# One of four final output tiles is made by ScalarE and GpSimd in place of VectorE

## What was changed

The root and the inverse of tile 1 are made as before, but VectorE then leaves tile 1. ScalarE multiplies the tile by the inverse (a Copy with a scale per partition) into the buffer that is stored, after the root of tile 1 and ahead of its sum of squares of tile 2. GpSimd multiplies that buffer in place by `final_g`. The stores go in the order 0, 2, 1, 3, all from SyncE.

```diff
-            for t in range(TT):
-                sp.wait_ge(s("final_rows"), t + 1)
+            for t in (0, 2, 1, 3):
+                if t == 1:
+                    sp.wait_ge(s("pool_final"), 1)
+                else:
+                    sp.wait_ge(s("final_rows"), (0, 2, 3).index(t) + 1)
                 sp.dma_start(out_rows[t], y_got[t][0]).then_inc(s(f"stored{t}"), 16)
...
             fetch(1, y_dram[:, :])
 
+            pool.wait_ge(s("rooted"), 1)
+            nc.gpsimd.tensor_tensor(y_got[1][0], y_got[1][0], final_row, MUL).then_inc(s("pool_final"), 1)
+
...
                                      bias=eps_col[:, :]).then_inc(s("root3"), 1)
+                if t == 1:
+                    act.wait_ge(s("inverse3"), 1)
+                    nc.scalar.activation(y_got[1][0], m_rows[:, 1, :], ACT.Copy,
+                                         scale=stat[:, 7, 1:2]).then_inc(s("rooted"), 1)
...
             def final_of(t):
                 dve.wait_ge(s("root3"), t + 1)
+                if t == 1:
+                    V.reciprocal(stat[:, 7, t:t + 1], stat[:, 6, t:t + 1]).then_inc(s("inverse3"), 1)
+                    return
                 link(V.reciprocal(stat[:, 7, t:t + 1], stat[:, 6, t:t + 1]))
```

## What the kernel has to compute

```python
def rmsnorm(x, g):
    xf = x.astype(jnp.float32)
    y = xf * lax.rsqrt(jnp.mean(xf * xf, axis=-1, keepdims=True) + EPS)
    return (y * g.astype(jnp.float32)).astype(x.dtype)

...
    for e in range(N_EXPERTS):
        hid = jax.nn.silu(t @ w1[e]) * (t @ w3[e])
        out = out + gate[:, e:e + 1] * (hid @ w2[e])
...
        x = x + hier_moe(h, ...)
    return rmsnorm(x, final_g)
```

## Baseline

| quantity | value |
|---|---|
| median of 3 runs | 815.78 us (814.85 to 817.33) |
| profiled execution, own time | 815.79 us |
| its span | 814.3 us |
| mean granted TensorE clock | 0.976 |
| TensorE busy | 768.3 us (94%) |
| VectorE busy | 568.8 us (70%) |
| ScalarE busy | 450.6 us (55%) |
| GpSimd busy | 42.6 us (5%) |
| last matmul ends | 791.4 us after the span's start |
| last VectorE instruction ends | 811.1 us |

### Its profile

How to read it: one execution, slowest core, us unless ns; L and a number is a source line. 1 busy time by engine, 2 the same in 40 slices (tenths; PEclk the granted TensorE clock), 3 DMA queues, 4 the chain that set the end, 5 groups by cost and what they waited for, 6 DMA issues and landing times.

```text
span 814.3 us, 9753 instructions
## 1 busy us (share of the span) xinstructions
PE 768.3 (94%) x3515; PEld 641.0 (79%) x3515; DVE 568.8 (70%) x677; ACT 450.6 (55%) x536; POOL 42.6 (5%) x77
## 2 busy tenths in 40 slices
PE   5999999999999999999999959999999999999970
PEld 4888888888888888888888859788888888888850
DVE  5617475235479747497355575999999999999965
ACT  6421344223356244666123453788888888888842
POOL 1100100000000000000000004000000000000021
PEclk9999999999999999999999979999999999999985
DMA  9723899533331432314326107999999999999845
GB/s 338 236 65 104 284 361 320 197 104 104 103 104 52 130 103 95 113 52 156 103 78 238 47 10 308 378 408 416 414 420 416 417 411 414 418 413 390 338 155 207
DMA packets 51122, 191.71 MB, mean 235 GB/s; under 512 B 3464, under 2 KB 6144, under 8 KB 42640
## 3 DMA queue, kind: packets, MB, share of 16 engines
q1 hardware_dynamic: 43120, 148.65, 48.4%
q0 software_dynamic: 7808, 42.56, 14.3%
q10 hardware_dynamic: 160, 0.05, 0.0%
HBM read 176.56 MB, written 30.41 MB: 254 GB/s over the span
## 4 chain that ended last, share of the span: by engine, by line
PE 93%; DVE 3%; DMA 2%; ACT 1%; issue 1%; ACTq 0%; POOL 0%; POOLq 0%; DVEq 0%
PE ps L1285 29%; PE ps L1287 29%; PE ps L1286 29%; PE ps L1448 2%; PE ps L1439 1%; PE ps L1440 1%; PE ps L1456 1%; DVE w_lo L840 1%; DMA raw<-expert_rows,pos_i 1%; DMA rows<-in_lru_lambda_dram 1%; PE ps L1291 1%; DVE m L1264 0%; ACTq L270 0%; ACT w_hi L509 0%; ACT y_hi L702 0%
## 5 line engine op out<-in xcount | busy, mean ns | idle before, releaser
L840 DVE TENSOR_TENSOR w_lo<-raw,w_hi 128x1024 fp32r<-128x1024 f32 (+1 forms) x275 | 328.3, 1219 | 181.9 <-ACT w_hi L509 174.8
L509 ACT ACTIVATE w_hi<-raw 128x1024 fp32r<-128x1024 f32 (+1 forms) x275 | 287.9, 1059 | 225.1 <-PE ps L1287 222.3
L1285 PE MATMUL ps<-w_hi,h_hi 128*128 128x512 f32 x448 | 178.6, 399 | 2.0 <-DVE h_lo L1164 1.4
L1287 PE MATMUL ps<-w_hi,h_lo 128*128 128x512 f32 x448 | 175.8, 392 | 0.0
L1286 PE MATMUL ps<-w_lo,h_hi 128*128 128x512 f32 x448 | 175.6, 392 | 0.0
L1285 PE MATMUL ps<-h_hi,w_hi 128*128 128x512 f32 x448 | 174.5, 389 | 1.0 <-DVE h_lo L887 1.0
L1286 PE MATMUL ps<-h_lo,w_hi 128*128 128x512 f32 x448 | 174.3, 389 | 0.0
L1287 PE MATMUL ps<-h_hi,w_lo 128*128 128x512 f32 x448 | 174.3, 389 | 0.0
L1285 PEld LDWEIGHTS ps<-w_hi,h_hi 128*128 128x128 f32 x448 | 84.9, 189 | 19.0 <-DVE h_lo L1164 1.6
L1287 PEld LDWEIGHTS ps<-w_hi,h_lo 128*128 128x128 f32 x448 | 84.8, 189 | 18.2
L1285 PEld LDWEIGHTS ps<-h_hi,w_hi 128*128 128x128 f32 x448 | 84.1, 188 | 18.9 <-issue 1.2
(11 more groups left out here) (223 smaller groups left out, 560.4 us busy)
## 6 DMA issues: line engine op xcount, KB each, us to landing
raw<-in_moe_w_dram SPq DMA_DIRECT2D x96, 1024.0 KB, 8.0
raw<-in_w_in_dram SPq DMA_DIRECT2D x28, 1024.0 KB, 5.2
expert_rows<-tc POOLq DMA_DIRECT2D x15, 512.0 KB, 7.8
td<-spread_rows POOLq DMA_DIRECT2D x14, 512.0 KB, 8.2
raw<-in_w_b_out_dram SPq DMA_DIRECT2D x4, 1024.0 KB, 5.0
raw<-in_w_o_dram SPq DMA_DIRECT2D x4, 1024.0 KB, 5.1
m<-in_x_dram SPq DMA_DIRECT2D x4, 512.0 KB, 5.3
raw<-in_w_a_out_dram SPq DMA_DIRECT2D x2, 1024.0 KB, 24.7
```

Source lines behind the costliest of these rows:

```text
L509: nc.scalar.activation(w_hi[:, dst_slot, 0:cols_n, :], src, ACT.Copy).then_inc(hi_made, 1)
L840: V.tensor_tensor(w_lo[:, slot, 0:n, :], src, w_hi[:, slot, 0:n, :], SUB).then_inc(lo_made, 1)
L1285: T.matmul(o, a_hi, b_hi, start=start, stop=False)
L1287: return T.matmul(o, a_lo, b_hi, start=False, stop=stop)
```

## Forecast, written ahead of the run

The prediction took the tail, one chain of VectorE, ScalarE and the stores, to bound the change. It added +1.0 us for the stores and 0.1 for the chain to 815.8, giving 816.9 us, range 815.3 to 818.8.

## On the chip

Change in run time: +0.28%.

The changed kernel takes 817.7 us (median of 22 runs, 815.71 to 820.19) against 815.6 us of the kernel before (22 runs). The ratio is 1.0028, 95% interval 1.0016 to 1.0039, or +2.3 us (+1.3 to +3.2); the medians themselves are 2.1 us apart.

What follows compares the result with a forecast made beforehand.

Steps and rivals of the forecast that it cites:

- VectorE's saving is eaten by ScalarE: In the tail, VectorE loses a 1.28 us multiply, but ScalarE's added Copy, about 1.06 us, delays tile 3's squares about 0.1 us.
- The last store queues behind two others: At the end, tile 1's store queues between tile 2's and the last, which lands no earlier than 814.9 us, before 813.8.
- the sum: For the whole tail: +1.0 us from the stores and 0.1 from the chain, 815.8 + 1.1 = 816.9 us.
- the chain: VectorE and ScalarE work up to the last root, inverse and multiply in the tail, forecast to come 0.1 us later.
- What holds tile 1's store back: In the tail, tile 1's store follows when GpSimd's multiply is done, 809.4 or 810.7 us; tile 2's goes out near 809.8.
- GpSimd holds up VectorE: In the tail, GpSimd's multiply might hold up VectorE's last multiplies; named only within the strongest way to slower, about 819 us.
- the way to a slower end: GpSimd's multiply takes some 6 us or holds up VectorE's last multiplies, about 819 us; slower by over 0.3% had chance 0.18.

## Afterwards

### Why the prediction was half right

The forecast was 816.9 us, +1.1 us, in the range 815.3 to 818.8 and within 0.3% as the likeliest case. Measured was 817.7 us, a ratio of 1.0028 (1.0016 to 1.0039), +2.3 us. The direction and the range held, and the ratio is inside 0.3% though its interval is not. The size is twice the forecast by the timed runs, and by the trace, +1.71 us, one and a half times.

The main cause of the slowdown is the stores' order. With the order put back to 0, 1, 2, 3 and all else kept, the ratio fell from 1.0028 to 1.0002 (0.9989 to 1.0016) and the tail in the trace by 1.08 us. With the order 0, 2, 1, 3 alone put into the kernel before, the ratio was 1.0021 (1.0003 to 1.0040) and the tail 0.91 us longer. The second cause, 0.64 us in the trace, is that GpSimd's multiply keeps VectorE's final multiply of tile 2 waiting. With both taken out (tile 1 then stored only scaled) the tail is 12.57 us from merge 1 to the end, against 12.65 before, and the ratio 1.0001 (0.9987 to 1.0015).

In the points below, times of the changed kernel are put on the clock of the kernel before by taking off 2.29 us.

- **VectorE's saving is eaten by ScalarE: right.** The prediction had merge 3 about 1.2 us earlier, the squares of tile 2 about 1.2 us later, and so no gain at the last root. Measured: 1.33 us earlier, 1.13 us later, and the last root 0.11 us earlier where 0.1 us later was forecast. Before, ScalarE was idle for 1.11 us ahead of the squares of tile 3, waiting for merge 3. The Copy moved the squares of tile 2 back by 1.13 us, and that used up this gap.
- **The last store queues behind two others: right.** The prediction reckoned the last landing from the landing of tile 2's store and 1.25 us of transfer for each of the two stores behind it. The three stores did go out without a gap at about 400 GB/s, some 1.3 us each. With GpSimd's multiply left out, the last store landed near 814.8 (its issue at 809.9, 3.8 us to landing, and 1.14 us for that kernel's earlier merge 1) where 814.9 was forecast, and the tail was 1.04 us longer than before where the sum says 1.1. The sum writes 1.0 us for this and 0.1 for the chain, while its own times, 814.9 against 813.8, are 1.1 apart. The chain adds nothing on top, as a landing that is set by the queue does not move with the last issue; the total is the same.
- **What holds tile 1's store back: in part the wrong reason.** The prediction let it go out "when GpSimd is done", 809.4 to 810.7 us, behind tile 2's at 809.8. GpSimd's multiply took 2.35 us against an estimate of two to three times 1.28, and was done at 809.2, 1.08 us before VectorE finished tile 2. The program order of the stores held tile 1 back, not GpSimd.
- **GpSimd holds up VectorE: the missing term.** The sum took VectorE's last multiplies at 1.28 us and named this only as the way to a slower end, at about 819 us. It happened, though mildly: the multiply of tile 2 took 1.92 us, the last multiply came 0.56 us later instead of 0.1, and tile 2's store went out at 810.3 instead of 809.8. As the last landing is counted from that store, it came at 815.5 instead of 814.9. This step was the sum's clear miss. A multiply of the same size put on GpSimd beside an otherwise unchanged tail cost more still, 1.58 us in the trace and a ratio of 1.0032 (1.0019 to 1.0045).

In the trace the terms add up: -0.1 us for the chain, +0.64 us for the wait for GpSimd, +1.2 us for the last landing, together 1.7 us, as measured there. The timed +2.3 us (1.3 to 3.2) holds that and doesn't settle more. How the timed difference divides stays open too. The stores' order moved the ratio by 2.4 thousandths without GpSimd's multiply and by 2.6 with it, some 2 us, where the traces give 1.1; GpSimd's multiply moved it by 0.1 and 0.3 thousandths, which is within the noise. The last matmul ended anywhere from 790.4 to 793.4 us in the seven traces, so what lies before the tail scatters by more than either term, and whether a part of the timed difference arose there is not shown.

The traces show the kind of conflict. On the changed kernel's own clock, while GpSimd's multiply ran from 809.16 to 811.51 us, VectorE's reciprocal, with one input, took its usual 0.16 us at 810.47; its multiply with two tensor inputs, started at 810.67, ended 1.28 us after about 811.31. With the multiply beside the unchanged tail, VectorE's merge had begun first and kept its 1.28 us, while GpSimd's multiply took 3.20 us; the two share no buffer. The Trainium skill, page "SBUF — State Buffer", section "Who interferes with whom", says that a VectorE instruction with two SBUF inputs contends with a GpSimd instruction that reads SBUF and that one with at most one input, outside the two-port modes, does not; that the pair of ports they share is an exclusive lock; and that the order of issue decides who is blocked. These traces agree: the reciprocal ran through in 0.16 us, and each time the one that came second waited, 1.92 and 3.17 us for VectorE and 3.20 us for GpSimd.

The Trainium skill, page "GPSIMD Engine Reference", section "Performance versus the Vector engine", gives about 2.6 cycles per element for a GpSimd tensor_tensor with two inputs (an add there, a multiply here). At the 1.2 GHz of that page's "Specifications" this would be an estimate of 2.2 us for 1,024 elements. The trace has 2.35 us, close to it.

### What to carry to other kernels

Before taking an operation off an engine, ask what the next result on the path waits for: here the last root waited for ScalarE, which got the work that VectorE lost. Put stores in the order in which their data come ready, and keep the one ahead of the last early; a finished tile that stands in line behind a later one moves its bytes just ahead of the last store, which here made the tail 1.1 us longer. Give GpSimd a two-input operation only where nothing on the path needs two-input work of VectorE for as long as it lasts (2.35 us here), since in these traces the two took turns.

### What the runs showed of the hardware

- VectorE and GpSimd took turns at two-input work: 1.28 us became 1.92 us and 3.17 us for VectorE, longer by 0.64 and 1.89 us, where 0.84 and 2.09 us of GpSimd's multiply were left; 2.35 us became 3.20 us for GpSimd where VectorE was first.
- Three stores of 0.52 MB that followed each other ran at 398 to 433 GB/s together in the changed kernel. A store alone landed 2.6 to 2.7 us after issue, of which some 1.3 us was moving bytes; back to back each added only the 1.3 us.
- ScalarE's Copy with a scale per partition took 1.15 us by its record, but the squares behind it started 1.05 us after it: 1.05 us is what it cost the engine here.
